# The doubling sums of a pooling mixer on GpSimd, and weight-converting copies issued one tile later

**Profiler page.** The page is one execution under the profiler, slowest core; times in us unless marked ns, Lnnn a source line. Parts: engine busy times, 40 slices in busy tenths (PEclk is TensorE's granted clock), DMA queues, the critical chain, the costliest instruction groups (busy, mean ns, idle before and its releaser), DMA issues.

```text
span 989.7 us, 14382 instructions; the slowest of 8 cores (980.3 to 989.7 us)
## 1 busy us (share of the span) xinstructions
PE 820.6 (83%) x4728; PEld 405.4 (41%) x4812; DVE 538.7 (54%) x1009; ACT 464.8 (47%) x747; POOL 64.5 (7%) x91
## 2 busy tenths in 40 slices
PE   1777498698696878597468799999999999998996
PEld 1344244343342453253123344444444444444662
DVE  2353655755745654444685236674466725666453
ACT  5287467557638652264115334544246423331351
POOL 2014021010000020011240000000000000000000
PEclk9998699899988998798789899999999999999998
DMA  9949999999999989822757323010421013000012
GB/s 235 165 62 182 157 126 151 145 190 135 164 172 129 156 234 337 280 58 69 221 156 232 141 107 107 5 40 1 146 68 43 1 43 128 1 1 2 1 61 104
DMA packets 72024, 117.66 MB, mean 119 GB/s; under 512 B 3895, under 2 KB 49606, under 8 KB 70512
## 3 DMA queue, kind: packets, MB, share of 16 engines
q0 software_dynamic: 43104, 38.31, 30.5%
q1 hardware_dynamic: 28848, 78.43, 25.2%
HBM read 123.19 MB, written 44.95 MB: 170 GB/s over the span
## 4 chain that ended last, share of the span: by engine, by line
PE 59%; DMA 16%; ACT 9%; DVE 8%; issue 6%; SPq 1%; DVEq 0%; ACTq 0%; POOL 0%; POOLq 0%
PE ps L702 16%; PE ps L665 14%; PE ps L669 13%; PE ps L332 6%; DMA x_d<-sb_xr 5%; PE ps L470 3%; DMA sb_xn<-x_d 3%; PE ps L682 2%; DMA sb_win<-w_in 2%; DMA o_hgrn_s<-sb_S0f 1%; DMA sb_xn<-x_tok 1%; DMA sb_xr<-x_tok 1%; DVE sb_mixT L1231 1%; DVE sb_A L1181 1%; ACT sb_hb L760 1%
## 5 line engine op out<-in xcount | busy, mean ns | idle before, releaser
L669 PE MATMUL ps<-sb_hT,sb_wup 128*128 128x512 bf16 x691 | 168.4, 384 | 11.9 <-DVE sb_mT L1396 11.1
L665 PE MATMUL ps<-sb_hT,sb_wup 128*128 128x512 bf16 x682 | 170.8, 391 | 3.9 <-DVE sb_hT L1107 1.7
L1018 ACT ACTIVATE sb_cbuf<-ps,sb_prm 128x512 f32<-128x512 f32 x88 | 68.2, 776 | 194.9 <-PE ps L665 97.5
L702 PE MATMUL ps<-sb_wdn,sb_mT 128*128 128x512 bf16 x685 | 154.5, 383 | 1.4 <-issue 0.2
L332 PE MATMUL ps<-sb_hT,sb_win 128*128 128x512 bf16 x500 | 121.6, 404 | 20.4 <-DVE sb_hT L1107 10.7
L669 PEld LDWEIGHTS ps<-sb_hT,sb_wup 128*128 128x128 bf16 x704 | 69.5, 99 | 97.9 <-issue 18.3
L665 PEld LDWEIGHTS ps<-sb_hT,sb_wup 128*128 128x128 bf16 x704 | 69.2, 100 | 86.1 <-issue 10.9
L702 PEld LDWEIGHTS ps<-sb_wdn,sb_mT 128*128 128x128 bf16 x704 | 68.8, 99 | 81.5 <-issue 3.9
L332 PEld LDWEIGHTS ps<-sb_hT,sb_win 128*128 128x128 bf16 x512 | 52.3, 103 | 85.6 <-issue 32.6
L1410 DVE SCALAR_TENSOR_TENSOR sb_cbuf<-ps,sb_prm,sb_cbuf 128x510 f32<-128x510 f32 x88 | 65.9, 749 | 9.2
L1455 DVE TENSOR_TENSOR sb_xd<-ps,sb_xd 128x512 f32<-128x512 f32 x34 | 23.5, 691 | 85.6 <-PE ps L702 82.7
(11 more groups left out here) (239 smaller groups left out, 989.1 us busy)
## 6 DMA issues: line engine op xcount, KB each, us to landing
up_d<-w_up POOLq DMA_DIRECT2D x22, 512.0 KB, 67.8
sb_wup<-up_d SPq DMA_DIRECT2D x11, 1024.0 KB, 17.9
sb_xd<-x_d SPq DMA_DIRECT2D x17, 512.0 KB, 3.5
y_tok<-sb_xd SPq DMA_DIRECT2D x17, 512.0 KB, 2.6
sb_xn<-x_tok SPq DMA_DIRECT2D x16, 512.0 KB, 10.8
sb_xr<-x_tok SPq DMA_DIRECT2D x16, 512.0 KB, 12.7
x_d<-sb_xr SPq DMA_DIRECT2D x16, 512.0 KB, 12.8
sb_xm<-x_d SPq DMA_DIRECT2D x12, 512.0 KB, 3.9
```

Source lines behind the costliest of these rows:

```text
L665: ins = pe.e.matmul(pa[:, :], lhsT=wup[:, r, kk, o:o + 128], rhs=hT[:, kk, :], start=(kk == 0), stop=(kk == 7))
L669: ins = pe.e.matmul(pb[:, :], lhsT=wup[:, r, kk, 256 + o:256 + o + 128], rhs=hT[:, kk, :], start=(kk == 0), stop=(kk == 7))
L702: ins = pe.e.matmul(p[:, :], lhsT=m, rhs=wdn[:, kk, c * 512:(c + 1) * 512], start=(kk == 0), stop=(kk == 21))
L1018: act.e.activation(out=cbuf[j % 3][:], in_=banks.of('a', t, j)[:, :], func=AF.Identity, scale=cw(2, j), bias=cb(j)).then_inc(c_id.tick(t, ...
```

**Starting point.**

| | us |
|---|---|
| median of 3 runs | 994.63 (994.36 to 996.06) |
| the profiled execution's own time | 990.69 |
| span of its slowest core (core 6) | 989.7 |
| spans of all cores | 980.3 to 989.7 |
| busy, TensorE matmul | 820.6 (83%) |
| busy, VectorE | 538.7 (54%) |
| busy, ScalarE | 464.8 (47%) |
| busy, GpSimd | 64.5 (7%) |
| mean granted TensorE clock, core 6 | 0.937 |

**Computes.**

```python
def pool_mixer(u, hist, pos0, pool_w, pool_scale):
    # trailing-window means (windows 2/4/8/16 for 4 channel groups of 64) minus token
    xp = concatenate([hist, u], axis=1)
    cs = concatenate([zeros, cumsum(xp, axis=1)], axis=1)
    for gi, w in enumerate((2, 4, 8, 16)):
        total = cs[:, 16:16 + L, sl] - cs[:, 16 - w:16 - w + L, sl]
        mean = total / minimum(w, pos + 1)
        outs.append(einsum("blc,cd->bld", mean - u[..., sl], pool_w[gi]))
    return concatenate(outs) * pool_scale

def trunk_layer(...):
    u, q, fp, i, g, qx = split(rmsnorm(x, ln1_g) @ w_in)
    x = x + concatenate([pool_mixer(u), hgrn2_mixer(q, fp, i, g), cross_attn(qx)]) @ w_out
    h = rmsnorm(x, ln2_g) @ w_up
    return x + (gelu(conv(h_a)) * h_b) @ w_down
```

**Change tried.** The first four tiles' doubling sums are taken out of VectorE's queue and put on GpSimd's as `pool_sums`, two for chunk 0 and four for chunk 1, with a signal `pool_sum` behind each; VectorE keeps the combinations. Chunk 1's sums wait for chunk 0's combinations, since they use the same two buffers. The decoding tile keeps all of it on VectorE, in `dve_pool_sample`. On GpSimd's queue the sums of tile `t` stand ahead of the copies of step `t`, and each copy waits for the normed rows of tile `t + 1` in place of `t`. The load of `wout` keeps its wait and stands behind the first tile's sums. A signal `y_ln` of the final norm is merged into `y_rs`.

```diff
@@ dve_pool, dve_pool_sample, dve_tile @@
 
-            sample = t == 4
-            L = 23 if sample else 527
-            if sample:
-                a, b, d = s_pA, s_pB, s_d
-                xs = lambda i, j: xp[:, c, :, i:j]
-                sl = lambda z, n: z[:, 0:16 * n].rearrange("p (b n) -> p b n", b=16)
-                sv = lambda z, n, i, j: sl(z, n)[:, :, i:j]
-                dv = s_d[:, c, :].rearrange("p (b t) -> p b t", t=8)
-            else:
-                a, b, d = pA, pB, dT
-                xs = lambda i, j: u[:, c, i:j]
-                sl = lambda z, n: z[:, 0:n]
-                sv = lambda z, n, i, j: z[:, i:j]
-                dv = dT[:, c, :]
-            w = 8 if sample else 512
-            dve.wait_ge(in_set(4, 'u') if sample else in_set(t, c))
-            if sample:
-                dve.wait_ge(xp_set(1)); dve.wait_ge(d_opp(0))
+            d = dT
+            halves = ((0, 64, pA, 14, 'lo', 2), (64, 128, pB, 12, 'hi', 4)) if c == 0 else ((0, 64, pA, 8, 'lo', 8), (64, 128, pB, 0, 'hi', 16))
+            if c == 0 and t:
+                dve.wait_ge(pool_mm(t - 1, 1))
+            for lo, hi, z, off, name, n in halves:
+                dve.wait_ge(pool_sum(t, c, n))
+                dve.e.scalar_tensor_tensor(out=dT[lo:hi, c, :], in0=z[lo:hi, off:off + 512], scalar=invw[lo:hi, c:c + 1], in1=u[lo:hi, c, 15:527],
+                                           op0=ALU.mult, op1=ALU.subtract).then_inc(pool_dve.tick(t, c, 'd' if name == 'hi' and t else name), 1)
+            if t == 0:
+
+                few = t1[0]
+                for lo, hi, z, off, n in ((lo, hi, z, off, name) for lo, hi, z, off, name, _ in halves):
+                    dve.e.tensor_tensor(out=few[lo:hi, c * 16:c * 16 + 15], in0=z[lo:hi, off:off + 15], in1=invcnt[lo:hi, c * 16:c * 16 + 15], op=ALU.mult).then_inc(pool_dve.tick(t, c, n, 1), 1)
+                for lo, hi, n in ((0, 64, 'lo'), (64, 128, 'hi')):
+                    dve.wait_ge(pool_dve(t, c, n, 1))
+                    ins = dve.e.tensor_tensor(out=d[lo:hi, c, 0:15], in0=few[lo:hi, c * 16:c * 16 + 15], in1=u[lo:hi, c, 15:30], op=ALU.subtract)
+                    ins.then_inc(pool_dve.tick(t, c, 'd' if n == 'hi' else 'first'), 1)
+
+        def dve_pool_sample(c):
+
+            t, L, a, b = 4, 23, s_pA, s_pB
+            xs = lambda i, j: xp[:, c, :, i:j]
+            sl = lambda z, n: z[:, 0:16 * n].rearrange("p (b n) -> p b n", b=16)
+            sv = lambda z, n, i, j: sl(z, n)[:, :, i:j]
+            dv = s_d[:, c, :].rearrange("p (b t) -> p b t", t=8)
+            dve.wait_ge(in_set(4, 'u')); dve.wait_ge(xp_set(1)); dve.wait_ge(d_opp(0))
             if c:
                 dve.wait_ge(pool_dve(t, 0, 'd'))
-            elif t:
-                dve.wait_ge(pool_dve(t - 1, 1, 'd')); dve.wait_ge(pool_mm(t - 1, 1))
 
             def comb(lo, hi, z, n, off, name):
-                dve.e.scalar_tensor_tensor(out=dv[lo:hi], in0=sv(z, n, off, off + w)[lo:hi], scalar=invw[lo:hi, c:c + 1], in1=xs(15, L)[lo:hi],
+                dve.e.scalar_tensor_tensor(out=dv[lo:hi], in0=sv(z, n, off, off + 8)[lo:hi], scalar=invw[lo:hi, c:c + 1], in1=xs(15, L)[lo:hi],
                                            op0=ALU.mult, op1=ALU.subtract).then_inc(pool_dve.tick(t, c, 'd' if name == 'hi' and t else name), 1)
 
             dve.e.tensor_tensor(out=sl(a, L - 1), in0=xs(1, L), in1=xs(0, L - 1), op=ALU.add).then_inc(pool_dve.tick(t, c, 2), 1)
@@ -1151,15 +1157,6 @@
                 dve.e.tensor_tensor(out=sl(b, L - 15), in0=sv(a, L - 7, 8, L - 7), in1=sv(a, L - 7, 0, L - 15), op=ALU.add).then_inc(pool_dve.tick(t, c, 16), 1)
                 dve.wait_ge(pool_dve(t, c, 16))
                 comb(64, 128, b, L - 15, 0, 'hi')
-            if t == 0:
-
-                few = t1[0]
-                for lo, hi, z, off, n in ((0, 64, a, 14 if c == 0 else 8, 'lo'), (64, 128, b, 12 if c == 0 else 0, 'hi')):
-                    dve.e.tensor_tensor(out=few[lo:hi, c * 16:c * 16 + 15], in0=z[lo:hi, off:off + 15], in1=invcnt[lo:hi, c * 16:c * 16 + 15], op=ALU.mult).then_inc(pool_dve.tick(t, c, n, 1), 1)
-                for lo, hi, n in ((0, 64, 'lo'), (64, 128, 'hi')):
-                    dve.wait_ge(pool_dve(t, c, n, 1))
-                    ins = dve.e.tensor_tensor(out=d[lo:hi, c, 0:15], in0=few[lo:hi, c * 16:c * 16 + 15], in1=u[lo:hi, c, 15:30], op=ALU.subtract)
-                    ins.then_inc(pool_dve.tick(t, c, 'd' if n == 'hi' else 'first'), 1)
 
         def dve_pool_out(t, c):
             out = s_mixT[:, c, :] if t == 4 else mixT[t % 2][:, c, :]
@@ -1242,7 +1239,7 @@
             dve_pool(t, 0)
             dve_pool(t, 1)
             if t < 3:
-                dve.wait_ge(pool_dve(t, 1, 'd'))
+                dve.wait_ge(pool_dve(t, 1, 'd')); dve.wait_ge(pool_sum(t, 1, 16))
                 dve.e.tensor_copy(out=u[:, :, 0:15], in_=u[:, :, 512:527]).then_inc(u_tail.tick(t), 1)
             dve_k1(t, 0)
             dve_k1(t, 1)
...
@@ the GpSimd queue @@
                 a, b = 6 * (n - 13), min(22, 6 * (n - 12))
                 pool.e.dma_start(out=dn_d[:, a:b, :], in_=w_dn.rearrange("(k p) n -> p k n", p=128)[:, a:b, :]).then_inc(c_dn.tick(n), 16)
 
+        def pool_sums(t, c):
+
+            pool.wait_ge(in_set(t, c))
+            if c:
+                pool.wait_ge(pool_dve(t, 0, 'd'))
+            elif t:
+                pool.wait_ge(u_tail(t - 1))
+            else:
+                pool.wait_ge(consts_set(1))
+            L = 527
+            pool.e.tensor_tensor(out=pA[:, 0:L - 1], in0=u[:, c, 1:L], in1=u[:, c, 0:L - 1], op=ALU.add).then_inc(pool_sum.tick(t, c, 2), 1)
+            pool.wait_ge(pool_sum(t, c, 2))
+            pool.e.tensor_tensor(out=pB[:, 0:L - 3], in0=pA[:, 2:L - 1], in1=pA[:, 0:L - 3], op=ALU.add).then_inc(pool_sum.tick(t, c, 4), 1)
+            if c:
+                pool.wait_ge(pool_sum(t, c, 4))
+                pool.e.tensor_tensor(out=pA[:, 0:L - 7], in0=pB[:, 4:L - 3], in1=pB[:, 0:L - 7], op=ALU.add).then_inc(pool_sum.tick(t, c, 8), 1)
+                pool.wait_ge(pool_sum(t, c, 8))
+                pool.e.tensor_tensor(out=pB[:, 0:L - 15], in0=pA[:, 8:L - 7], in1=pA[:, 0:L - 15], op=ALU.add).then_inc(pool_sum.tick(t, c, 16), 1)
+
         def pool_keys(g):
             pool.wait_ge(c_k(0)); pool.wait_ge(mixh_set(3, 3))
             if g >= 2:
@@ -1579,11 +1595,14 @@
             for gi in range(4):
                 c, o = gi // 2, (gi % 2) * 64
                 pool.e.dma_start(out=wbd[o:o + 64, c, o:o + 64], in_=pool_w[gi, :, :]).then_inc(d_wbd.tick(gi), 16)
-            pool.wait_ge(ah_T(1))
-            pool.e.dma_start(out=wout[:], in_=w_out.rearrange("(k p) n -> p k n", p=128)).then_inc(d_wout.tick(0), 16)
-            for t in range(3):
-                for s in range(4):
-                    pool.wait_ge(hb_set('n1', t, s))
+            for t in range(4):
+                pool_sums(t, 0)
+                pool_sums(t, 1)
+                if t == 0:
+                    pool.wait_ge(ah_T(1))
+                    pool.e.dma_start(out=wout[:], in_=w_out.rearrange("(k p) n -> p k n", p=128)).then_inc(d_wout.tick(0), 16)
+                for s in range(4 if t < 3 else 0):
+                    pool.wait_ge(hb_set('n1', t + 1, s))
                     k = 4 * t + s
                     for n in range(17 * k // 12, 17 * (k + 1) // 12):
                         pool_cast(n)
```

More of the change, by code:

```diff
@@ L259, in program @@
         in_mm, in_set, v_mm, vtk_set = sig('in_mm'), sig('in_set'), sig('v_mm'), sig('vtk_set')
-        pool_dve, pool_mm, pool_set, u_tail = sig('pool_dve'), sig('pool_mm'), sig('pool_set'), sig('u_tail')
+        pool_dve, pool_sum, pool_mm, pool_set, u_tail = sig('pool_dve'), sig('pool_sum'), sig('pool_mm'), sig('pool_set'), sig('u_tail')
         pp_T, pp_set, d_opp = sig('pp_T'), sig('pp_set'), sig('d_opp', 16)
@@ L274, in program @@
         co_T, co_set, d_co = sig('co_T'), sig('co_set'), [sig('d_co%d' % i, 16) for i in range(2)]
-        dn_mm, xd_set, y_sq, y_ln, y_rs, y_set = sig('dn_mm'), sig('xd_set'), sig('y_sq'), sig('y_ln'), sig('y_rs'), sig('y_set')
+        dn_mm, xd_set, y_sq, y_rs, y_set = sig('dn_mm'), sig('xd_set'), sig('y_sq'), sig('y_rs'), sig('y_set')
         d_sp, d_ohs, d_ops = sig('d_sp', 16), [sig('d_ohs%d' % i, 16) for i in range(4)], sig('d_ops', 16)
@@ L1050, in act_y @@
             act.wait_ge(y_sq(t, s)); act.wait_ge(consts_set(0))
-            act.e.activation(out=stat[:, 40 + n % 4:41 + n % 4], in_=stat[:, 16 + n % 4:17 + n % 4], func=AF.Ln, bias=epsc).then_inc(y_ln.tick(t, s), 1)
-            act.wait_ge(y_ln(t, s))
+            act.e.activation(out=stat[:, 40 + n % 4:41 + n % 4], in_=stat[:, 16 + n % 4:17 + n % 4], func=AF.Ln, bias=epsc).then_inc(y_rs.tick(t, s, 'ln'), 1)
+            act.wait_ge(y_rs(t, s, 'ln'))
             if n >= 4:
@@ L1338, in dve_sample @@
             if j in (1, 2):
-                dve_pool(4, j - 1)
+                dve_pool_sample(j - 1)
             if j == 3:
```

**Effect.** About level: a run takes 0.41% more time than it did.

The changed kernel takes 999.08 us, the median of 20 runs, against 994.67 us for 20 runs of the kernel before taken with them: a ratio of 1.0041, 95% interval 1.0026 to 1.0056, so about 4 us slower.

The account below looks back on a forecast made before the run. It took the first 350 us to be bound by a chain of ScalarE, VectorE, TensorE and next-token loads. Terms of 0 for the sums, perhaps -3 us and +2 us for transfers gave 993.6 us, range 985.5 to 1002 us.

Parts of the forecast that it names:

- What is taken off VectorE is idle time, worth nothing: In the first four tiles, VectorE's six doubling sums, some 4.2 us a tile, precede idling before the scan; moving them gains 0.
- GpSimd's sums take 1.2 to 2 us each and fit in the slack before the scan: Second tile: six sums and handshakes take 7 to 12 us, tail copy ends 130 to 136 us, scan stays at 138.90 us.
- The copies' queue stays nearly backlogged, with issues of ten to sixteen at a time, and they end 0 to 10 us later: Copies' first issue moves from 72 to about 82 us; their end, about 354 us before, comes 0 to 10 us later.
- The load of the next tokens at 84.63 us gains perhaps 3 us: The 11.31 us load the chain waits for at 84.63 us loses a few competing transfers: perhaps -3 us.
- Stores and loads near 355 us cost +2 us: Stores and loads near 355 us, around the copies' end, were put at +2 us against the token load's gain.
- The strongest way to the other side: Copies end 10 to 15 us later and the residual's stores and reloads after 355 us run against them, giving 1001 us.

**Why the prediction was wrong.**

The main cause of the loss: held back by one tile of normed rows, the converting copies ended at 366.0 us in place of 358.2 us (medians of eight cores), and the store of the residual at about 355 us, with the reload behind it, had to share the DMA engines with them for longer, ahead of the up projection. That store landed at 358.7 to 361.7 us before and at 364.1 to 370.4 us after; the five transfers on the chain between 311 and 420 us grew from 64.8 to 72.1 us, the up projection began at 398.8 in place of 392.4 us, and the kernel took 999.08 us against 994.67 us (ratio 1.0041, interval 1.0026 to 1.0056). With the later copies alone, sums left on VectorE, it took 1.0020 (1.0001 to 1.0039) of the time before, and the whole change on that same chip 1.0027 (1.0008 to 1.0046). With the sums alone on GpSimd, copies early, it took 1.0005 (0.9976 to 1.0033). With the last four copies alone held back until about 310 us, so that the copies ended at 387.4 us, it took 1.0201 (1.0169 to 1.0233, from two times). The times of the two halves alone overlap in their intervals; what parts them is the chain. With the later copies alone the store took 3.9 to 14.1 us, long where the copies ended late, with the sums alone 3.4 to 5.7 us.

Point by point:

- *What is taken off VectorE is idle time, worth nothing.* Right. With the sums left out altogether, not even put elsewhere, the kernel took 1.0000 (0.9982 to 1.0018) of its time.
- *GpSimd's sums take 1.2 to 2 us each and fit in the slack before the scan.* Right in effect. They took 1.06 us, the last of a tile 1.27 us, mostly below the estimate; VectorE was through with the combinations and the tail copy at 133.8 us, inside the 130 to 136 us given, and still idled 5.03 us for ScalarE before the scan. The GPSIMD Engine Reference of the Trainium skill, section "Engine selection", calls GpSimd about 2x slower at two-input operations; here 1.06 us stands against VectorE's 0.71 us, 1.5 times, and the measurement decides.
- *The copies' queue stays nearly backlogged, with issues of ten to sixteen at a time, and they end 0 to 10 us later.* Right in the end: 7.8 us. The issues came in smaller lots, 4, 6, 6, 6, 1, 2 and 3 copies, and even so the queue was empty only once, for 0.2 to 2.9 us at about 154 us on seven of the eight cores.
- *The load of the next tokens at 84.63 us gains perhaps 3 us.* Wrong. On the slowest core's chain it took 12.39 us after, 11.31 us before; over the cores that have it in the chain, 10.6 to 12.5 us against 10.7 to 12.2 us. Four copies, those of two steps, now start at 83.6 us, just ahead of it, and a short backlog held it up as a long one had. At 310 us the two kernels were level.
- *Stores and loads near 355 us cost +2 us.* This is the term that failed. The store alone that begins at 355 us went from 3.55 to 12.64 us on the slowest cores (from 6.8 to 12.0 us in medians of the cores that have it in the chain), the reload behind it from 12.64 to 15.35 us (from 12.6 to 13.5 us in medians), and the chain's five transfers grew by 7.3 us, the start of the up projection by 6.4 us. The prediction gave no working for its +2 us, and it did not ask what on the chain begins right behind the copies' present end. On the slowest core the copies before ended at 354.9 us, and the store began at 355.13 us: the row in the chain was short because they had ended. On most other cores it ran beside the last 3 to 7 us of them and landed within 3 us of their end. A few us more of copies put all of it beside them. The DMA page of the Trainium skill (DMA: Bandwidth & Descriptors, section "Queues, rings and completion order") says that each engine takes turns between the queues that have work, at the grain of a packet; the trace agrees as far as it goes, with 12.64 us for 512 KB beside the copies against 3.55 us behind them.
- *The strongest way to the other side*, copies ending 10 to 15 us later and 1001 us, named the mechanism that came true. A loss of over 0.2% was given a chance of 0.30, the least of the three, and this mechanism a delay of 10 us or more; 7.8 us were enough to make it the main effect.

The time lay inside the range of 985.5 to 1002 us, but a small gain was called likeliest and a loss of 4 us came.

What stays open: why the copies end only 7.8 us later after a start 10.3 us later (medians of eight cores) and up to 2.9 us of empty queue; they went through somewhat faster, and no run shows why. The size of the loss isn't fixed either: the whole change took 1.0041 of the time before on one chip and 1.0027 on the other. Nor can the runs exclude an effect of the sums of 0.1 or 0.2%.

**What to carry to other kernels.**

Before background transfers are delayed, look at what on the critical chain begins just behind their present end. A chain transfer that is short there (3.55 us where its like takes 12 us) says that the end of the background work is a limit already; here an end 7.8 us later cost 4 us of the kernel. And an offload is priced by the idle time that the relieved engine has behind the work, not by the work's busy time: where that idle time is longer, the offload brings nothing, and what a reordering made along with it costs is not paid back. Here the copies could have stayed where they were: with the sums alone moved the kernel took 1.0005 of its time.

**What the runs showed of the hardware.**

A combination on VectorE that ran beside a GpSimd sum took more than twice as long as one with none beside it, as the view of its line in the kernel after shows (operation, count: duration ns min/median/max, first and last start us, form):

```profile
L1118 DVE SCALAR_TENSOR_TENSOR sb_dT<-sb_pA,sb_cst,sb_u x8: 1643/1746/1853, 36.9 to 287.5; 64x512 bf16<-64x512 f32 x8
L1118 DVE SCALAR_TENSOR_TENSOR sb_dT<-sb_pB,sb_cst,sb_u x8: 751/752/754, 38.5 to 289.4; 64x512 bf16<-64x512 f32 x8
```

The first of each pair starts together with the second or last sum on GpSimd: 124.77 us beside 124.81 us, 130.90 beside 130.94 us. It took 1.64 and 1.85 us in place of 0.75 us, and ended 0.54 and 0.54 us after the sum did. Four of the eight lie beside a sum of 1.06 us, the last of each tile beside one of 1.27 us. The Trainium skill (SBUF — State Buffer, section "Who interferes with whom") says that a VectorE instruction with two SBUF inputs contends with a GpSimd instruction that reads SBUF, and calls the shared ports an exclusive lock. The trace agrees: the combination took 0.89 us more beside a sum of 1.06 us and 1.10 us more beside one of 1.27 us. It was VectorE that waited, although its combination is recorded as starting 0.04 us before the sum. It cost this kernel nothing that the times show, since VectorE idled behind it.
